# A mixture-of-experts trunk on one core: the busiest expert taken once, behind the job loop, with 192 slots

## Chip, cores and metric

One core of one Trainium2 chip runs the whole program. The time is device microseconds of one execution; the kernel before took 1822.37 us (median of 3 runs, 1821.16 to 1823.04).

## What is computed

Two layers on 256 tokens and 16 meta tokens, width 1024. Each layer mixes tokens (attention, convolution, pooling, gates), then comes a feed-forward part: dense in layer 0, and in layer 1 eight experts of which each token takes two:

```python
logits = (hf @ w_router) + b_router
top_v, top_i = lax.top_k(logits, 2)
gates = jax.nn.softmax(top_v, axis=-1)
combine = jnp.sum(jax.nn.one_hot(top_i, 8) * gates[..., None], axis=1)
for e in range(8):
    y = swiglu(hf, w_e_gate[e], w_e_up[e], w_e_down[e])   # (silu(h@wg) * (h@wu)) @ wd, inner width 3584
    out = out + combine[:, e:e + 1] * y
```

All of it is float32. Evaluated on the reference's inputs, the router gives the eight experts 65, 146, 51, 41, 53, 68, 32 and 88 tokens. Only tokens 16 and later are returned.

## The kernel before

**Precision.** A product of float32 numbers is made of three products of rounded ones: ScalarE (ACT) rounds a weight block into `w_hi` (L1308), VectorE (DVE) makes the rest `w_lo` (L1702), and the activations have a high and a low part too. `split_matmuls` (L1010) then issues high x high, low x high and high x low, each a matmul with 128 columns of activations held and 512 columns of weights moving.

**Jobs.** Up to the router the program is straight code. From the router's counts VectorE works out how many jobs there are: one for each expert, and one more for an expert with more than 128 tokens (L1714 to L1736; `n_jobs` and `job_table`, in which a job has its expert and which 128 of that expert's tokens it takes). Then every engine runs a loop over the jobs (L656, L741, L1043, L1299, L1745). The engines keep in step by semaphores alone; the order on each is the order of the code.

**One job.** The expert's weights are 42 blocks of 1 MB (gate, up and down, in the order of `expert_sequence`, L21). SyncE (SP) loads them into a ring `raw` of 7 blocks and waits for the block's `lo_ready` before it fills its place again (L659). The inner width goes in 7 groups `i` of 512: `product("g", i)` and `product("u", i)` make gate and up, two blocks each; VectorE forms the hidden values `ehid` (L1765); `turn(i)` transposes them (L1057), ScalarE and VectorE split the result (`act_hi`, `act_lo`); `down(i)` multiplies by two down blocks (L1076). On TensorE (PE) the calls stand as g(i), turn(i-1), u(i), down(i-1), so that what a turn waits for was made one product earlier. A block is 12 matmuls, a job 504.

**Rows in and out.** The tokens of the next job are gathered from DRAM by an indirect DMA of GpSimd (POOL) into `xrow` (L746) and transposed by `turn_rows` (L1066). The result is scaled into `ytok` by ScalarE (L1330) and added to the rows of the output by an indirect DMA that accumulates (L751); both DMAs follow a small `held` instruction (L737). Slots without a token go to spare rows behind the output's 256. The last round of the loop works on blocks that nobody needs: it loads, rounds and splits 3 blocks (`AHEAD`) past the end.

Of the kernel before, what the change touches and what calls it, by code (L numbers as in the profile page):

```python
# [15 lines left out]
P = 128  # L16
BANK = 512
# [70 lines left out]
def trunk_program(nc, shapes, h0, constants, norm_ffn, w_in, w_attn_o, w_conv_o, w_pool_o, w_out, w_ff_gate, w_ff_up,  # L88
# [87 lines left out]
    MAX_JOBS = EXPERTS + 2 * SEQ // (P + 1)  # L176
    TABLE = MAX_JOBS + 1

# [40 lines left out]
    SPARE, N_OUT = P, 3  # L219
# [3 lines left out]
    with ctx:  # L223
# [19 lines left out]
        iota_f = sb("iota_f", [P, SLOTS])  # L243
# [36 lines left out]
        n_jobs = sb("n_jobs", [P, 2], I32)  # L280
# [22 lines left out]
        base = -(-nc.sbuf_base // 32) * 32  # L303
        top = {}

        def at(plan, name, shape, dt=F32, over=None):

            start = top.get(plan, base) if over is None else where[over]
            where[name] = start
            top[plan] = max(top.get(plan, base), -(-(start + 4 * int(np.prod(shape[1:]))) // 32) * 32)  # L310
            return nc.alloc_sbuf_tensor_at(name, shape, dt, offset=start)
# [43 lines left out]
        iota_i = rms[:, 1, 0:SLOTS].bitcast(I32)  # L355
# [18 lines left out]
        jobf = at("experts", "jobf", [P, 2, TABLE])  # L374
# [82 lines left out]
        y_taken = sem("expert_result_scaled")  # L457
        hi_ready = sem("high_part_ready")
# [161 lines left out]
        def _(sp):  # L620
# [29 lines left out]
            sp.dma_start(xs_rows[SEQ:SEQ + SPARE, :], xrow[:, :]).then_inc(s_xs, 16)  # L650
# [4 lines left out]
            last = sp.value_load(n_jobs[0:1, 1:2], min_val=EXPERTS - 1, max_val=MAX_JOBS - 1)  # L655
            with sp.Fori(0, last) as job:  # L656
# [9 lines left out]
            for b in range(RAW, EB + AHEAD):  # L666
                sp.wait_ge(lo_ready, last * EB + (b - RAW + 1))
                expert_block(EXPERTS - 1, b % EB)
# [4 lines left out]
        def _(pool):  # L673
# [6 lines left out]
            pool.iota(iota_i, pattern=[[1, SLOTS]], base=0, channel_multiplier=0).then_inc(consts, 1)  # L680
# [44 lines left out]
            pool.dma_start(out[SEQ:SEQ + SPARE, :], xrow[:, :]).then_inc(s_out, 16)  # L725
# [6 lines left out]
            jobs = pool.value_load(n_jobs[0:1, 0:1], min_val=EXPERTS, max_val=MAX_JOBS)  # L732
# [5 lines left out]

            pool.tensor_tensor(held[:, :], spare[:, 0:1], spare[:, 1:2], ALU.add).then_inc(held_step, 1)

            with pool.Fori(0, jobs) as job:  # L741
# [10 lines left out]
                                        compute_op=ALU.add).then_inc(s_out, 16)  # L752
            pool.wait_ge(s_out, jobs * 16 + 16 * N_OUT)
            pool.wait_ge(held_step, jobs * 2 + 1)
# [4 lines left out]
        def _(pe):  # L759
# [279 lines left out]
            turn_slots(psum[3])  # L1039
            pe.wait_ge(routed, 3)  # L1040
            jobs = pe.value_load(n_jobs[0:1, 0:1], min_val=EXPERTS, max_val=MAX_JOBS)

            with pe.Fori(0, jobs) as job:  # L1043
# [60 lines left out]
                down(FB - 1)  # L1104


        @block.scalar
        def _(act_e):
# [188 lines left out]
            jobs = act_e.value_load(n_jobs[0:1, 0:1], min_val=EXPERTS, max_val=MAX_JOBS)  # L1297
            a_(silu_warm[:, 0:1], ones[:, 0:1], ACT.Silu)
            with act_e.Fori(0, jobs) as job:  # L1299
# [28 lines left out]
                for half in range(2):  # L1328
                    wait_split_used(act_e, job, EB - 1)
                    a_(ytok[:, half * BANK:(half + 1) * BANK], psum[6 + half][:, :], ACT.Copy, scale=gate_now[:, 0:1]).then_inc(y_taken, 1)  # L1330


        @block.vector
        def _(dve):
# [307 lines left out]
            for t in (cum, jobf):  # L1642
                steps.did(v.memset(t[:, :, :], 0.0))
            dve.wait_ge(ss_ready, 2)
# [39 lines left out]
            def select(e, part):  # L1684

                for j in range(2):
                    v.tensor_scalar(psel[:, j, :], iota_f[:, bass.ds(part * P, P)], pos[:, j, bass.ds(e, 1)], mask[:, j, bass.ds(e, 1)],
# [26 lines left out]
            steps.did(v.tensor_scalar(cum[:, 0, EXPERTS:], bank[:, 2 * EXPERTS:3 * EXPERTS], float(P), 1.0, ALU.is_gt, ALU.add))  # L1714
# [7 lines left out]
            low_part(0, 1)  # L1722
            for n in range(3):
# [3 lines left out]
            v.tensor_copy(n_jobs[:, 0:1], cum[:, 3, 2 * EXPERTS - 1:])  # L1727
            v.tensor_scalar(n_jobs[:, 1:2], cum[:, 3, 2 * EXPERTS - 1:], -1.0, None, ALU.add).then_inc(routed, 1)
# [5 lines left out]
            steps.did(v.tensor_tensor(jobf[:, 1, 1:], jobf[:, 0, 1:], jobf[:, 0, 0:TABLE - 1], ALU.is_equal))  # L1734
            steps.settle()
            v.tensor_copy(job_table[:, :, :], jobf[:, :, :]).then_inc(routed, 1)  # L1736
# [5 lines left out]
            dve.wait_ge(routed, 3)  # L1742
            jobs = dve.value_load(n_jobs[0:1, 0:1], min_val=EXPERTS, max_val=MAX_JOBS)

            with dve.Fori(0, jobs) as job:  # L1745
# [8 lines left out]
                for i in range(FB + 1):  # L1754
# [11 lines left out]
                    if i == SLOTS_AT - 2:  # L1766
# [13 lines left out]
                low_parts(EB + AHEAD - 1)  # L1780

# [30 lines left out]
```

## Time and profile before

| | |
|---|---|
| runs | 1821.16, 1822.37, 1823.04 us |
| the profiled execution | 1822.11 us, of which the span of the profile is 1820.3 us |
| TensorE busy | 1756.1 us (96%) |
| VectorE, ScalarE, GpSimd busy | 1372.5, 1150.0, 337.9 us |
| moved by DMA | 514.13 MB |
| mean granted TensorE clock | 0.98 of full |

The profile counts an engine as busy while an instruction of it runs. Its chain of waits goes back from the last instruction, at each step to what released it. A row's releaser is the semaphore event that came last. The job loop runs from 728 to 1807 us of the span; what comes ahead of it is the two layers up to the router.

### The profile page before, as it was taken

What the parts mean: (1) busy time and instruction counts of PE and PEld (TensorE: products, weight loads), DVE (VectorE), ACT (ScalarE), POOL (GpSimd) and SP (SyncE); (2) the same over time, 40 slices, a digit from 0 to 9 for tenths busy, and PEclk for the clock granted to TensorE, in tenths of its full rate; (3) what the DMA queues carried; (4) which work ended last, traced back from release to release, by engine and by line L of the source; (5) the groups of instructions that cost most, each with busy time, mean ns of one, the idle gap of its engine ahead of it and who ended that gap; (6) DMA issues with size and microseconds to landing.
All of it is one profiled execution on the core that took longest, in us unless ns stands there. A gap on an engine that the chain in (4) does not pass through costs nothing.

```text
span 1820.3 us, 26241 instructions
## 1 busy us (share of the span) xinstructions
PE 1756.1 (96%) x9882; PEld 1531.7 (84%) x9882; DVE 1372.5 (75%) x1330; ACT 1150.0 (63%) x1057; POOL 337.9 (19%) x130
## 2 busy tenths in 40 slices
PE   7989989999898998999999999999999999999997
PEld 6988979999898888888888888888888888888885
DVE  7963653450597365988888888888888888888887
ACT  4565443443445543777777777777777777777775
POOL 0335227778012520010000100101001001010010
PEclk9999989999999998999999999999999999999998
DMA  6532435554454236999999999999999999999994
GB/s 224 177 116 93 140 117 161 163 183 165 146 171 139 94 138 246 356 385 357 383 388 372 376 363 394 376 357 388 381 374 379 361 396 369 369 385 382 374 388 173
DMA packets 144254, 514.13 MB, mean 282 GB/s; under 512 B 8208, under 2 KB 81984, under 8 KB 95424
## 3 DMA queue, kind: packets, MB, share of 16 engines
q1 hardware_dynamic: 140208, 498.80, 73.0%
q0 software_dynamic: 3984, 14.45, 2.8%
q8 instruction: 44, 0.72, 0.2%
q14 instruction: 18, 0.15, 0.0%
HBM read 505.34 MB, written 7.88 MB: 282 GB/s over the span
## 4 chain that ended last, share of the span: by engine, by line
PE 91%; DVE 5%; ACT 2%; issue 1%; DMA 0%; POOL 0%; ACTq 0%; POOLq 0%; DVEq 0%
PE bank L1018 57%; PE bank L771 24%; PE bank L972 3%; PE bank L1063 2%; DVE bank L1489 1%; ACT w_hi L1117 1%; PE bank L881 1%; DVE w_lo L1362 1%; PE bank L786 1%; PE bank L904 1%; PE bank L905 1%; PE bank L814 0%; DVE gates L1584 0%; PE bank L1073 0%; DMA out_y<-ytok,slot_now 0%
## 5 line engine op out<-in xcount | busy, mean ns | idle before, releaser
L1702 DVE TENSOR_TENSOR w_lo<-raw,w_hi 128x2048 fp32r<-128x2048 f32 x381 | 867.3, 2290 | 117.7 <-ACT w_hi L1308 117.4
L1308 ACT ACTIVATE w_hi<-raw 128x2048 fp32r<-128x2048 f32 x378 | 727.8, 1925 | 212.6 <-PE bank L1018 212.6
L1018 PE MATMUL bank<-w_hi,xg_hi 128*128 128x512 f32 x1008 | 400.1, 397 | 1.2 <-DVE xg_lo L1709 1.2
L1018 PE MATMUL bank<-w_hi,xg_lo 128*128 128x512 f32 x1008 | 394.5, 391 | 0.0
L771 PE MATMUL bank<-hn_hi,w_hi 128*128 128x272 f32 (+1 forms) x1152 | 348.7, 303 | 22.8 <-DVE hn_lo L1386 8.6
L771 PE MATMUL bank<-hn_lo,w_hi 128*128 128x272 f32 (+1 forms) x1152 | 339.1, 294 | 0.0
L771 PE MATMUL bank<-hn_hi,w_lo 128*128 128x272 f32 (+1 forms) x1152 | 338.6, 294 | 0.0
L699 POOL TENSOR_TENSOR w_lo<-raw,w_hi 128x2048 fp32r<-128x2048 f32 (+1 forms) x53 | 240.2, 4552 | 240.4 <-ACT w_hi L1117 240.4
L1018 PE MATMUL bank<-w_lo,xg_hi 128*128 128x512 f32 x1008 | 272.0, 392 | 0.0
L771 PEld LDWEIGHTS bank<-hn_hi,w_hi 128*128 128x128 f32 x1152 | 225.5, 196 | 31.0 <-issue 19.3
L771 PEld LDWEIGHTS bank<-hn_lo,w_hi 128*128 128x128 f32 x1152 | 226.2, 196 | 0.5
L771 PEld LDWEIGHTS bank<-hn_hi,w_lo 128*128 128x128 f32 x1152 | 225.7, 196 | 0.0
L1018 PEld LDWEIGHTS bank<-w_lo,xg_hi 128*128 128x128 f32 x1008 | 189.6, 188 | 41.7
L1018 PEld LDWEIGHTS bank<-w_hi,xg_hi 128*128 128x128 f32 x1008 | 189.7, 188 | 40.0 <-issue 1.2
L1018 PEld LDWEIGHTS bank<-w_hi,xg_lo 128*128 128x128 f32 x1008 | 189.8, 188 | 39.1
L1117 ACT ACTIVATE w_hi<-raw 128x2048 fp32r<-128x2048 f32 (+1 forms) x92 | 173.7, 1890 | 69.2 <-PE bank L972 36.9
L737 POOL TENSOR_TENSOR held<-spare 128x1 f32<-128x1 f32 x18 | 26.9, 1496 | 1017.1 <-ACT ytok L1330 526.7
L1018 PE MATMUL bank<-w_hi,act_hi 128*128 128x512 f32 x504 | 199.5, 396 | 0.0
L1018 PE MATMUL bank<-w_hi,act_lo 128*128 128x512 f32 x504 | 197.4, 392 | 0.0
L1018 PE MATMUL bank<-w_lo,act_hi 128*128 128x512 f32 x504 | 156.0, 391 | 0.0
L1362 DVE TENSOR_TENSOR w_lo<-raw,w_hi 128x2048 fp32r<-128x2048 f32 x39 | 88.9, 2282 | 38.9 <-ACT w_hi L1117 38.9
L1018 PEld LDWEIGHTS bank<-w_lo,act_hi 128*128 128x128 f32 x504 | 94.7, 188 | 21.3
(269 smaller groups left out, 1749.9 us busy)
## 6 DMA issues: line engine op xcount, KB each, us to landing
raw<-in_w_e SPq DMA_DIRECT2D x381, 1024.0 KB, 7.1
raw<-in_w_in SPq DMA_DIRECT2D x42, 1024.0 KB, 5.0
raw<-in_w_ff_gate SPq DMA_DIRECT2D x11, 1024.0 KB, 5.3
raw<-in_w_ff_up SPq DMA_DIRECT2D x11, 1024.0 KB, 5.3
raw<-in_w_ff_down SPq DMA_DIRECT2D x10, 1024.0 KB, 4.9
raw<-in_w_out SPq DMA_DIRECT2D x8, 1024.0 KB, 4.8
raw<-in_w_attn_o SPq DMA_DIRECT2D x4, 1024.0 KB, 5.0
fbm<-f_rows POOLq DMA_DIRECT2D x2, 1088.0 KB, 6.6
```

The costliest lines, as they stand in the source:

```text
L699: pool.tensor_tensor(block_shape(w_lo, n % SPLIT, n), block_shape(raw, n % RING, n), block_shape(w_hi, n % SPLIT, n).bitcast(F32), ALU.sub ...
L737: pool.tensor_tensor(held[:, :], spare[:, 0:1], spare[:, 1:2], ALU.add).then_inc(held_step, 1)
L771: mm = nc.tensor.matmul(bank[:, t0:L], w_part[:, kt, c0:c0 + P], x, start=(kt == 0 and n == 0), stop=(kt == kts - 1 and n == 2))
L786: mm = nc.tensor.matmul(bank[:, 0:L], ones[:, :], sq[:, kt, :], start=(kt == 0), stop=(kt == KD - 1))
L881: mm = nc.tensor.matmul(bank[0:n, c0:c0 + keys], qkT[b:b + HD, i, a:a + n], qkT[b:b + HD, QT + i, 0:keys], start=True, stop=True)
L972: mm = nc.tensor.matmul(banks[d][:, 0:L], w_part[:, kt, d * P:(d + 1) * P], x[:, f, :], start=(f == 0 and n == 0), stop=(f == FT - 1 and n ...
L1018: mm = nc.tensor.matmul(bank[:, :], lhs, w[:, k, c:c + BANK], start=(first and n == 0), stop=(last and n == total - 1))
L1063: tr = nc.tensor.transpose(psum[3][:, f * P:(f + 1) * P], ehid[:, f * P:(f + 1) * P], ident[:, :])
L1117: a_(block_shape(w_hi, n % SPLIT, n), block_shape(raw, n % RING, n), ACT.Copy).then_inc(block_high, 1)
L1308: a_(w_hi[:, b % SPLIT, :], raw[:, b % RAW, :], ACT.Copy).then_inc(hi_ready, 1)
L1362: v.tensor_tensor(block_shape(w_lo, n % SPLIT, n), block_shape(raw, n % RING, n), block_shape(w_hi, n % SPLIT, n).bitcast(F32), ALU.subtra ...
L1702: v.tensor_tensor(w_lo[:, b % SPLIT, :], raw[:, b % RAW, :], w_hi[:, b % SPLIT, :].bitcast(F32), ALU.subtract).then_inc(lo_ready, 1)
```

## The change

It takes the busiest expert out of the loop. That expert's first 128 tokens and up to 64 more go through its weights together, once, in code of its own behind the loop; the job table skips it (it keeps a job in the loop only for tokens beyond 192), and its entry stands at the table's end. Expert 0 can't be chosen, since its blocks are loaded before the counts are known.

The 64 more tokens are held in TensorE as 128 columns: 64 high parts and 64 low parts (`xg_c`, `act_c`). So `more_matmuls` needs two matmuls for what takes three otherwise, w_hi and w_lo, each against both parts. High and low products come out in different rows of the result, and are added later: for gate and up by a float32 matmul with two stacked identities (`twice`), which also transposes; for down by copying rows 64 to 127 (`y_c`) and adding them. Behind the loop a block thus has 12 + 8 matmuls. Each group has one more pair of products, copies of ScalarE and VectorE for them, and 8 float32 matmuls in `turn_last`; the order on TensorE is g(i), u(i), first half of down(i-1), turn(i), second half of down(i-1). The two scatters at the end, of 128 and of 64 slots, wait for the loop's scatters but not for each other. The loads past the end are gone. The buffers placed by `at` begin at multiples of 128 bytes, not of 32; with that the weight ring begins at byte 90368 of a partition, before at 89408.

```diff
     AHEAD, SLOTS_AT = 3, 3
-    MAX_JOBS = EXPERTS + 2 * SEQ // (P + 1)
+    MORE = P // 2
+    MIN_JOBS, MAX_JOBS = EXPERTS - 1, EXPERTS - 1 + 2 * SEQ // (P + 1)
...
-        base = -(-nc.sbuf_base // 32) * 32
+        LINE = 128
+        base = -(-nc.sbuf_base // LINE) * LINE
...
@@ SyncE
+            e = sp.value_load(job_table[0:1, 0, bass.ds(jobs, 1)], min_val=0, max_val=EXPERTS - 1)
+            for b in range(RAW, EB):
+                sp.wait_ge(lo_ready, jobs * EB + (b - RAW + 1))
+                expert_block(e, b)
...
@@ GpSimd, ahead of the loop and behind it
+            pool.wait_ge(slots_c, 3)
+            pool.indirect_dma_start(xrow_c[:, :], None, xs_rows[:, :], bass.IndirectOffsetOnAxis(slot_from_c[:, 0:1], 0)).then_inc(s_gather_c, 16)
...
+            pool.wait_ge(y_taken, jobs * 2 + 4)
+            pool.wait_ge(s_out, jobs * 16 + 16 * N_OUT)
+            hold_for(jobs * 2 + 1)
+            pool.indirect_dma_start(out[:, :], bass.IndirectOffsetOnAxis(slot_now[:, 0:1], 0), ytok[:, :], None,
+                                    compute_op=ALU.add).then_inc(s_out, 16)
+            pool.wait_ge(y_taken_c, 2)
+            pool.wait_ge(s_out, jobs * 16 + 16 * N_OUT)
+            hold_for(jobs * 2 + 2)
+            pool.indirect_dma_start(out[:, :], bass.IndirectOffsetOnAxis(slot_to_c[:, 0:1], 0), xrow_c[:, :], None,
+                                    compute_op=ALU.add).then_inc(s_out, 16)
...
@@ TensorE, ahead of the loop and behind it
+            pe.wait_ge(sel_c, 3)
+            for j in range(2):
+                mm = nc.tensor.matmul(psum[1][:, 0:4], psel_c[:, j, :, :], ids[:, j, 0:4], start=(j == 0), stop=(j == 1))
...
+            def more_matmuls(bank, terms, w_h, w_l, first, last):
+                n, total = 0, 2 * len(terms)
+                for w in (w_h, w_l):
+                    for x, k, c in terms:
+                        mm = nc.tensor.matmul(bank[:, :], x, w[:, k, c:c + BANK], start=(first and n == 0), stop=(last and n == total - 1))
...
+            def turn_last(i):
+                pe.wait_ge(hid_done, jobs * FB + (i + 1))
+                for f in range(4):
+                    tr = nc.tensor.transpose(psum[0][:, f * P:(f + 1) * P], ehid[:, f * P:(f + 1) * P], ident[:, :])
+                tr.then_inc(turn_done, 1)
+                pe.wait_ge(gate_taken_c, i + 1)
+                pe.wait_ge(up_taken_c, i + 1)
+                for n, t in enumerate((gate_c, up_c)):
+                    for f in range(4):
+                        c = (4 * n + f) * MORE
+                        mm = nc.tensor.matmul(psum[1][:, c:c + MORE], t[:, f * P:(f + 1) * P], twice[:, :], start=True, stop=True)
...
+            pe.wait_ge(s_gather_c, 16)
+            for k in range(KD):
+                tr = nc.tensor.transpose(psum[3][:, k * MORE:(k + 1) * MORE], xrow_c[0:MORE, k * P:(k + 1) * P], ident[0:MORE, 0:MORE])
...
+            for i in range(FB):
+                if i > 0:
+                    pe.wait_ge(turn_ready, jobs * FB + i)
+                    pe.wait_ge(hid_done_c, i)
+                product_last("g", i, psum[0], psum[1])
+                product_last("u", i, psum[2], psum[3])
+                if i > 0:
+                    down_last(i - 1, 0)
+                turn_last(i)
+                if i > 0:
+                    down_last(i - 1, 1)
+            for h in range(2):
+                down_last(FB - 1, h)
...
@@ ScalarE, behind the loop, in each group
+                high_parts_last(min(epos["u", i, 1] + 3, EB - 1))
+                act_e.wait_ge(turn_done, jobs * FB + (i + 1))
+                a_(act_hi[:, i % 2, :], psum[0][:, :], ACT.Copy).then_inc(turn_high, 1)
...
@@ VectorE, between the counts and the loop
+            steps.did(v.max(most[:, :], counts[:, 1, :]))
+            steps.did(v.tensor_scalar(counts[:, 2, :], counts[:, 0, :], float(P), 1.0, ALU.is_gt, ALU.add))
+            steps.settle()
+            steps.did(v.max_index(most_at[:, :], most[:, :], counts[:, 1, :]))
...
```

Three places on the engines, as the built programs have them (a row is line, instruction, output<-inputs, size; x4 is four alike; TENSOR_LOAD reads a number of the job table into a register, ISA and REGISTER_ALU compute what a wait or an address needs). First VectorE between the job table and the low parts `xg_lo` of the first job's tokens, which TensorE waits for. Before:

```order
L1732 TENSOR_REDUCE jobf<-cmp 128x12
L1734 TENSOR_TENSOR jobf<-jobf 128x11
L1736 CAST job_table<-jobf 128x24
L1709 TENSOR_TENSOR xg_lo<-bank,xg_hi 128x512 x2
L1693 COPY slot_sums<-bank 128x3
```

With the change:

```order
L1932 SCALAR_TENSOR_TENSOR job_table<-jobf 128x12
L1935 TENSOR_LOAD n_jobs
L1935 ISA x2
L1936 ISA
L1936 TENSOR_LOAD job_table
L1936 ISA x2
L1939 ISA
L1939 TENSOR_SCALAR psel_c<-iota_f,pos,mask 128x128
L1939 ISA
L1939 TENSOR_SCALAR psel_c<-iota_f,pos,mask 128x128
L1941 REGISTER_ALU
L1941 COPY ids<-comb 128x2
```

The pair of `xg_lo` now follows behind the last of these rows: two register loads and three instructions stand ahead of it, besides those that find the busiest expert further up.

Second TensorE around the first turn of a job. Before, the end of g(1), turn(0) and the start of u(1):

```order
L1018 MATMUL bank<-w_hi,xg_lo 128x512
L1018 MATMUL bank<-w_lo,xg_hi 128x512 x4
L1059 ISA
L1063 MATMUL bank<-ident,ehid 128x128 x4
L1046 REGISTER_ALU
L1018 MATMUL bank<-w_hi,xg_hi 128x512
```

With the change, behind the loop, the end of u(0), turn(0) and the start of g(1):

```order
L1178 MATMUL bank<-w_hi,xg_c 128x512 x4
L1178 MATMUL bank<-w_lo,xg_c 128x512 x4
L1197 ISA
L1199 MATMUL bank<-ident,ehid 128x128 x4
L1206 MATMUL bank<-twice,gate_c 128x64 x4
L1206 MATMUL bank<-twice,up_c 128x64 x4
L1186 REGISTER_ALU
L1080 MATMUL bank<-w_hi,xg_hi 128x512
```

The first turn stood one whole product behind the values that it turns; now it stands directly behind the product that gives them, and the next product directly behind it. From the second turn on half a down product stands on either side.

Third GpSimd at the end. Before, the loop's last rows and what follows:

```order
L737 TENSOR_TENSOR held<-spare 128x1
L751 DMA out_y<-ytok,slot_now 384x1024
L741 REGISTER_ALU
L741 COMPARE_AND_BRANCH
L753 ISA
L754 ISA
L755 TENSOR_TENSOR held<-spare 128x1
```

With the change:

```order
L786 TENSOR_TENSOR held<-spare 128x1
L808 DMA out_y<-ytok,slot_now 512x1024
L785 REGISTER_ALU
L786 TENSOR_TENSOR held<-spare 128x1
L813 DMA out_y<-xrow_c,slot_to_c 512x1024
L815 REGISTER_ALU
L816 REGISTER_ALU
L817 TENSOR_TENSOR held<-spare 128x1
```

A second `held` and a second scatter stand between the first scatter and the wait for both.

## Rows read from the trace of the kernel before

**Rows 1.** The page: busy time and share; busy tenths, 40 slices.

```profile
PE 1756.1 (96%) x9882; PEld 1531.7 (84%) x9882; DVE 1372.5 (75%) x1330; ACT 1150.0 (63%) x1057; POOL 337.9 (19%) x130
...
PE   7989989999898998999999999999999999999997
```

**Rows 2.** Busy us of each engine in one stretch of the loop, clock, DMA.

```profile
core 0: us, PE busy (x) PEld busy (x) DVE busy (x) ACT busy (x) POOL busy (x), PEclk, DMA share, GB/s
...
942.00:1054.00 112.00, 112.00 (x512) 92.30 (x511) 98.78 (x63) 83.82 (x59) 7.45 (x4) 1.00 0.97 377
```

**Rows 3.** The chain of waits, end of the program: start us, us, what.

```profile
1785.85 2.75 PE bank L1018 x12
1788.60 0.44 PE bank L1063 x4
...
1800.48 0.87 PE bank L1073 x8
...
1809.38 0.59 ACT ytok L1330
...
1811.34 5.92 DMA out_y<-ytok,slot_now
```

**Rows 4.** Line L1073, once a job: ns min/median/max, first and last start.

```profile
L1073 PE MATMUL bank<-ident,xrow x72: 272/273/273, 841.5 to 1801.1; 128*128 128x128 f32 x72
```

**Rows 5.** Waits of SP's queue, 830 to 1800 us: total, times, longest.

```profile
SPq L638 <- DVE w_lo L1702: 763.2, 337, 3.3
```

**Rows 6.** Groups of instructions: busy us, mean ns; idle before, releaser.

```profile
L1702 DVE TENSOR_TENSOR w_lo<-raw,w_hi 128x2048 fp32r<-128x2048 f32 x381 | 867.3, 2290 | 117.7 <-ACT w_hi L1308 117.4
L1308 ACT ACTIVATE w_hi<-raw 128x2048 fp32r<-128x2048 f32 x378 | 727.8, 1925 | 212.6 <-PE bank L1018 212.6
...
L1765 DVE TENSOR_TENSOR ehid<-bank,esilu 128x512 f32<-128x512 f32 x63 | 43.0, 683 | 0.0
```

**Rows 7.** Timeline of TensorE ahead of the loop: start, us, instructions.

```profile
709.62 3.71 PE L995 MATMUL bank<-wrg,hT 128*128 128x8 f32 x32
...
727.90 0.49 PE L1018 MATMUL bank<-w_hi,xg_hi 128*128 128x512 f32 x1 [1.15 <-DVE xg_lo L1709]
```

**Rows 8.** Timelines of VectorE and SP, router to loop.

```profile
715.16 0.18 DVE L1661 CAST mif<-mi 128x16 f32<-128x16 uint32 x1
715.37 0.23 DVE L1664 TENSOR_SCALAR oh<-iota_f,mif 128x8 f32<-128x8 f32 x1
...
724.50 0.18 DVE L1736 CAST job_table<-jobf 128x24 int32<-128x24 f32 x1
...
727.07 0.69 DVE L1709 TENSOR_TENSOR xg_lo<-bank,xg_hi 128x512 fp32r<-128x512 f32 x1 [1.09 <-ACT xg_hi L1293]
...
726.51 6.68 SPq L638 DMA_DIRECT2D raw<-in_w_e  x3
```

**Rows 9.** Timelines, start of the second job: TensorE, ScalarE, VectorE.

```profile
847.85 0.40 PE L1018 MATMUL bank<-w_hi,xg_hi 128*128 128x512 f32 x1
...
849.88 1.24 ACT L1330 ACTIVATE ytok<-bank,gate_now 128x512 f32<-128x512 f32 x2
...
850.01 2.29 DVE L1702 TENSOR_TENSOR w_lo<-raw,w_hi 128x2048 fp32r<-128x2048 f32 x1 [0.45 <-ACT w_hi L1308]
```

**Rows 10.** Stretches around a wait of TensorE; columns as in rows 2.

```profile
585.00:587.50 2.50, 0.03 (x1) 0.00 (x0) 2.43 (x5) 0.00 (x0) 1.21 (x1) 1.00 0.48 141
587.50:590.00 2.50, 0.07 (x1) 0.10 (x2) 1.60 (x7) 2.06 (x7) 0.00 (x0) 0.56 1.03 341
590.00:594.50 4.50, 4.50 (x22) 4.35 (x23) 1.22 (x5) 4.09 (x9) 0.00 (x0) 0.50 0.11 37
...
726.50:727.50 1.00, 0.25 (x3) 0.16 (x2) 0.43 (x1) 0.84 (x3) 0.00 (x0) 1.00 0.03 8
```

**Rows 11.** Timelines of ScalarE and GpSimd at the end.

```profile
1806.90 1.91 ACT L1308 ACTIVATE w_hi<-raw 128x2048 fp32r<-128x2048 f32 x1 [0.83 <-PE bank L1018]
...
1810.19 0.99 POOL L737 TENSOR_TENSOR held<-spare 128x1 f32<-128x1 f32 x1 [58.49 <-ACT ytok L1330]
1811.34 1.60 POOL L751 DMA_INDIRECT out_y<-ytok,slot_now  x1 [0.15 <-issue]
```

**Rows 12.** Timeline of TensorE in layer 1's gates, neighbouring input tiles.

```profile
579.04 0.28 PE L771 MATMUL bank<-hn_hi,w_lo 128*128 128x256 f32 x1
579.16 0.28 PE L771 MATMUL bank<-hn_hi,w_hi 128*128 128x256 f32 x1
...
579.51 0.28 PE L771 MATMUL bank<-hn_hi,w_hi 128*128 128x256 f32 x1
```

More of the change, by code:

```diff
@@ L279, in trunk_program @@
         job_table = sb("job_table", [P, 2, TABLE], I32)
-        n_jobs = sb("n_jobs", [P, 2], I32)
+        n_jobs = sb("n_jobs", [P, 1], I32)
+        counts = sb("counts", [P, 4, EXPERTS])
+        most = sb("most", [P, 8])
+        most_at = sb("most_at", [P, 8], U32)
+        busiest = sb("busiest", [P, 8])
+        past_end = sb("past_end", [P, 1])
+        twice = sb("twice", [P, MORE])
+        slot_sums_c = sb("slot_sums_c", [P, 4])
+        slot_gap_c = sb("slot_gap_c", [P, 2])
+        spare_c = sb("spare_c", [P, 2])
+        slot_from_c = sb("slot_from_c", [P, 1], U32)
+        slot_to_c = sb("slot_to_c", [P, 1], U32)
         small = {n: sb(n, [P, 2]) for n in ("ss", "sms", "srt", "srs", "gap", "pexp", "pden", "pr0", "pr1")}
@@ L309, in at @@
             where[name] = start
-            top[plan] = max(top.get(plan, base), -(-(start + 4 * int(np.prod(shape[1:]))) // 32) * 32)
+            top[plan] = max(top.get(plan, base), -(-(start + 4 * int(np.prod(shape[1:]))) // LINE) * LINE)
             return nc.alloc_sbuf_tensor_at(name, shape, dt, offset=start)
@@ L654, in _ @@
             sp.wait_ge(routed, 3)
-            last = sp.value_load(n_jobs[0:1, 1:2], min_val=EXPERTS - 1, max_val=MAX_JOBS - 1)
-            with sp.Fori(0, last) as job:
+            jobs = sp.value_load(n_jobs[0:1, 0:1], min_val=MIN_JOBS, max_val=MAX_JOBS)
+            with sp.Fori(0, jobs) as job:
                 e0 = sp.value_load(job_table[0:1, 0, bass.ds(job, 1)], min_val=0, max_val=EXPERTS - 1)
@@ L731, in _ @@
             pool.wait_ge(s_out, N_OUT * 16)
[L732 removed]
+            jobs = pool.value_load(n_jobs[0:1, 0:1], min_val=MIN_JOBS, max_val=MAX_JOBS)
             def hold_for(count):
@@ new lines, in down_last @@
+            def down_last(i, h):
+                if h == 0:
+                    pe.wait_ge(turn_ready, jobs * FB + (i + 1))
+                    pe.wait_ge(act_ready_c, i + 1)
+                    if i == 0:
+                        pe.wait_ge(y_taken, jobs * 2 + 2)
+                b = epos["d", i, h]
+                pe.wait_ge(lo_ready, jobs * EB + (b + 1))
+                parts = weight_rows(w_hi, b), weight_rows(w_lo, b)
+                first, last = i == 0 and h == 0, i == FB - 1 and h == 1
+                for half in range(2):
+                    mm = split_matmuls(psum[6 + half], [(act_hi[:, i % 2, f * P:(f + 1) * P], act_lo[:, i % 2, f * P:(f + 1) * P], f - 2 * h, half * BANK)
+                                                        for f in range(2 * h, 2 * h + 2)], *parts, first, last)
+                if last:
+                    mm.then_inc(down_done, 1)
+                for half in range(2):
+                    mm = more_matmuls(psum[4 + half], [(act_c[:, i % 2, f, :], f - 2 * h, half * BANK) for f in range(2 * h, 2 * h + 2)],
+                                      *parts, first, last)
+                mm.then_inc(split_used, 1)
@@ L1107, in _ @@
+            for h in range(2):
+                down_last(FB - 1, h)
         @block.scalar
@@ L1643, in _ @@
                 steps.did(v.memset(t[:, :, :], 0.0))
+            steps.did(v.memset(counts[:, 1, 0:1], -1.0))
+            v.tensor_tensor(twice[:, :], ident[:, 0:MORE], ident[:, MORE:P], ALU.add).then_inc(twice_ready, 1)
             dve.wait_ge(ss_ready, 2)
@@ L1783 @@
+            low_parts_last(EB - 1)
+            for half in range(2):
+                dve.wait_ge(y_half_c, half + 1)
+                v.scalar_tensor_tensor(xrow_c[0:MORE, half * BANK:(half + 1) * BANK], psum[4 + half][0:MORE, :], slot_sums_c[0:MORE, 3:4],
+                                       y_c[0:MORE, half, :], ALU.mult, ALU.add).then_inc(y_taken_c, 1)
 _INS = ["h0", "small", "norm_ffn", "w_in", "w_attn_o", "w_conv_o", "w_pool_o", "w_out", "w_ff_gate", "w_ff_up", "w_ff_down", "w_e"]
```

189 lines of the change are left out of this document (163 added, 26 removed).

## Prediction

> **What bounds the kernel now.** I read the page's busy shares first: TensorE is busy 96% of the span, and in the right half of its row of tenths without a gap [rows 1]. The busy time by stretch says it more sharply: in 112 us of the job loop TensorE is busy 112.00 us at the full clock, VectorE 98.78 [rows 2]. The chain of waits then shows what the time is made of: at the end of the program it runs through TensorE's matmuls alone, 12 of them in 2.75 us, which is 0.229 us each, 4 transposes in 0.44, 8 in 0.87 [rows 3]. The loop is bound by TensorE. SP's queue waits for VectorE to free a buffer 337 times [rows 5], so the weights come early, and what a DMA gains or loses inside the loop costs nothing.
>
> A job is read from a line that occurs once in each: the first transposes of gathered rows start at 841.5 us, the last at 1801.1, eight jobs later [rows 4]: 119.95 us a job. Of it 504 matmuls x 0.229 = 115.4; the other 4.5 are transposes and the few small matmuls. The 381 splits of line L1702 [rows 6] are 9 x 42 + 3, so there are nine jobs: one expert has more than 128 tokens. By the counts it has 146, under 192.
>
> **The change, part by part.**
>
> *The last pass in place of two jobs.* The loop runs 7 jobs instead of 9: -2 x 119.95 = -239.9 us. Behind it comes the pass of 42 blocks x 20 matmuls = 840. They have the shapes of rows that exist (128 columns held, 512 moving), so 840 x 0.229 = 192.4. In each of 7 groups come 4 transposes, 0.44, and 8 float32 matmuls of 64 columns. The trace has no such shape at the full clock; float32 matmuls of 8 columns stand as two records each, 32 records in 3.71 us [rows 7], 0.116 a record, and a transpose of 128 columns costs 0.44 / 4 = 0.11 [rows 3]. 64 columns lie between, so 16 records x 0.116 = 1.86 (0.11 would give 1.76). Seven times 2.30 is 16.1. The 8 transposes of gathered rows at the start cost at most the 0.87 of those in a job.
>
> Then the waits in the pass. At its start TensorE needs `xg_c` after its first 12 matmuls: 0.87 + 2.75 = 3.6 us after the loop's end. ScalarE has a split and `ytok` to finish, up to 849.88 + 1.24 when the job began at 847.85, and VectorE a split up to 850.01 + 2.29, 4.45 us after the job's start [rows 9]; the low part adds 0.68 (as `ehid`, the same 128x512 from PSUM, [rows 6]). So 5.1 against 3.6: a wait of 1.5 us. In group 0 nothing stands between u(0), the turn and g(1). The turn waits for `ehid`, 0.68 and the semaphores, 1.0 in all. Then g(1) waits for `act_lo` and `hid_c`, which on VectorE stand behind a split whose high part can't start before u(0) ends: 1.93 + 2.29 [rows 6], 0.68 and about 0.4 for half the width, with hand-overs 5.6 us after u(0), while TensorE is through at 1.0 + 0.44 + 1.86 = 3.3. That is 2.3 more, 3.3 in all. From group 1 on each half of a down product covers 20 matmuls = 4.6 us on either side of the turn, more than these chains: no wait, and without that cover each group would pay the 3.3. ScalarE and VectorE have in a group 6 splits of 1.93 or 2.29 and under 3.5 us of copies each, 17 of TensorE's 29.8 us. The pass: 192.4 + 16.1 + 0.9 + 1.5 + 3.3 = 214.2, or **-25.7** against two jobs. The two waits can lie between 0 and twice my figure, as the queues fall.
>
> *Ahead of the loop.* VectorE gets eight instructions in five dependent steps that find the busiest expert, then three more for the table, two register loads, and three to select the extra rows. A dependent small step takes 0.2 us (715.16 to 715.37, [rows 8]); with the second instructions of a step I count 1.35 + 0.3, and 0.7 for the last three. For a register load no row stands alone. SP passes from the table's end, 724.68, to its first block, 726.51, over two of them and a branch [rows 8], so one is under 0.9; from below, 0.1. I take 0.5, in the middle, since SP's stretch holds more than loads. In all 3.4. VectorE now reaches the first `xg_lo` at 728.2; the second began at 727.07, after a wait of 1.09 for ScalarE [rows 8], so part of the delay was waiting time. It ends at 729.5 for 727.76: 1.7 us later, and TensorE with it. The small chain for the extra slots, behind the third split, adds 0.2 once. **+1.9**, bounds 1.0 and 4.0.
>
> SP's queue starts its first new block 1.6 us later, with 7 blocks in the ring: nothing. GpSimd's extra zeroing DMA and gather lie beside 100 us of other work: nothing.
>
> *The end.* Before, after the last matmul ScalarE first splits a block that nobody needs, 1.91 us [rows 11], then scales `ytok`; then `held`, 1.37 us from `ytok`'s end at 1809.97 [rows 3] to the scatter at 1811.34, and 5.92 until it has landed [rows 3]. Now the first scatter's part is done while TensorE works on the last 8 matmuls. After them come two copies and two additions, 2.1 us, `held` and the issue, 1.4, and 5.92, but GpSimd is at the first scatter's issue (1.60, [rows 11]) until 2.5 us after the last matmul, so about 3.8 + 5.92 for the former 4.5 + 5.92. **-0.5** with a little for two scatters at once; if they fully share, +3; at best -1.
>
> *Alignment.* In layer 1's gates [rows 12] stand neighbouring input tiles of 272 columns, 1088 bytes apart, so they lie alternately on and 64 bytes beside a multiple of 128, and each matmul starts 0.12 us after the last. I take nothing.
>
> *The clock.* A wait of 4.9 us in the layer-1 attention lets the granted clock fall to 0.50, and TensorE works 4.5 us at half of it before it rises: 2.3 us lost [rows 10]. A wait of 1.15 us ahead of the loop leaves it at 1.00 [rows 7, 10]. Group 0 has 3.3 us of waits within 5.6 us, with only small matmuls between, nearer to the first. I take one fall, **+2.3**, bounds 0 and three falls, 6.9.
>
> Sum, against the profiled execution's 1822.1 us (0.3 under the median of the runs): 1822.1 - 25.7 + 1.9 - 0.5 + 2.3 = **1800.1 us**. The Trainium skill (TensorE: Matmul & The Clock Gate, Part 1: The HAM clock gate) says that the slow clock is the default and activity is what releases it, which speaks against a pass with new waits. The trace agrees for the long wait and shows none like group 0's. With no fall the sum is 1797.8. The same page (section Wait — 56ns, not 53.3ns?) gives 215.7 ns between warm matmuls of 512 columns; the trace has 229. By the page's figure the pass would gain 23.4, an estimate, and the sum be 1802.4; the measurement decides.
>
> **The rivals.**
>
> *Waits in every group.* If the order on ScalarE or VectorE lets each group stall as group 0 does, each further group costs 3.3 + 2.3: 6 x 5.6 = 33.6, so 1833.7 us, slower. It decides where the chain from the turn to `hid_c` outgrows the 4.6 us of half a down product: a split queued ahead of each `act_lo` (4.2 us) is the danger. Against it: that split's input is freed when u(i) ends, a whole half down product ahead of the turn, so it is over by then. The price turns to a loss from about four such groups.
>
> *The operands' place matters.* If starts off a multiple of 128 bytes are what makes 229 ns of 512 columns at 2.4 GHz (213), the 4368 matmuls of loop and pass save 16 ns each, 70 us: 1730. The even distances speak against it [rows 12].
>
> *The job count does not fall.* Were the busiest expert over 192, or the table not to skip it, the loop would run 8 jobs and the pass come on top: 1800 + 120 = 1920. The 146 tokens exclude the first.
>
> *The gain is eaten around the pass.* Leaving the loop, scatters in turn and register loads at their upper ends, all clock falls: up to 1814.
>
> **How the numbers follow.** The forecast's own case gets 0.88: 1800.1, and its bounds fill the range. Waits in every group 0.04, alignment 0.02, job count 0.01, eaten gain above the range 0.05. Low end: 1822.1 - 25.7 - 2.4 (half the waits) + 1.0 - 1.0 + 0 = 1794. High end: pass with twice the waits, 4.8 more, and the upper ends of the rest reach 1814; I stop at 1808, since they need not come together. A measurement of this kernel tells 0.2%, 3.6 us, from no change: faster by more 0.94, within 0.01, slower 0.05.
>
> **What would show it.** 8 x 42 = 336 splits by VectorE, TensorE at 100% in 7 jobs of 119.95; a pass of about 214 us between the loop's end and the last matmul, with waits of 1 to 3 us at its start and in group 0 only; the first job starting 1.9 us later; both scatters in flight together; the clock at 0.50 once, in group 0. Waits of TensorE in groups 1 to 6 would make the prediction wrong, as would a changed distance of matmuls.

## The result, and the profile after

| | before | changed |
|---|---|---|
| median of the runs, us | 1822.7 (1821.16 to 1824.77) | 1811.07 (1810.64 to 1814.65) |
| profiled execution, its span | 1822.11, 1820.3 | 1810.64, 1808.9 |
| ratio, 95% interval | | 0.9936 [0.9922, 0.9951] |

The change gains 11.6 us where 22.3 were forecast (1822.4 - 1800.1), and the time lies above the range. The page of the changed kernel looks as expected (busy shares and tenths, as [rows 1]):

```profile
PE 1741.2 (96%) x9786; PEld 1509.2 (83%) x9786; DVE 1275.7 (71%) x1302; ACT 1062.5 (59%) x1014; POOL 331.8 (18%) x128
...
PE   7989989999899997999999999999999999999997
```

The number of splits says that the work is the expected one: 336 by VectorE, so seven jobs and the pass (groups, as [rows 6]).

```profile
L1882 DVE TENSOR_TENSOR w_lo<-raw,w_hi 128x2048 fp32r<-128x2048 f32 x336 | 767.2, 2291 | 173.4 <-ACT w_hi L1451 98.9
```

What is lost shows in two views. The line that occurs once a job (as [rows 4]) stands 121.63 us apart, (1574.1 - 844.3) / 6, where it stood 119.95 apart by the same count:

```profile
L1140 PE MATMUL bank<-ident,xrow x56: 270/272/273, 844.3 to 1574.1; 128*128 128x128 f32 x56
```

This count, the prediction's and that of all expectations, runs from the first of one job's eight transposes to the last of another's, seven transposes too far: 0.10 us a job too many over eight jobs and 0.13 over six. From first to first a job took (1800.32 - 841.47) / 8 = 119.86 us and takes (1573.31 - 844.32) / 6 = 121.50 (timelines of TensorE: start, us, instructions; the first two rows from before, the others from the changed kernel):

```profile
841.47 1.03 PE L1073 MATMUL bank<-ident,xrow 128*128 128x128 f32 x8
...
1800.32 1.04 PE L1073 MATMUL bank<-ident,xrow 128*128 128x128 f32 x8
```

```profile
844.32 1.03 PE L1140 MATMUL bank<-ident,xrow 128*128 128x128 f32 x8
...
1573.31 1.03 PE L1140 MATMUL bank<-ident,xrow 128*128 128x128 f32 x8
```

The jobs named with the experiments are in the longer count, to be set beside the expectations; the table by distance has those from first to first.

And the busy time by stretch (columns as in [rows 2]) has TensorE busy through the loop at the full clock, as before, but with 503 instructions in the 112 us that held 512. The third row is the pass, from the loop's end to the last matmul:

```profile
942.00:1054.00 112.00, 112.00 (x503) 91.22 (x502) 98.40 (x63) 82.17 (x56) 7.50 (x4) 1.00 0.95 366
728.80:1579.90 851.10, 851.08 (x3809) 692.46 (x3809) 744.28 (x473) 623.75 (x423) 54.36 (x28) 1.00 0.96 370
1579.90:1796.90 217.00, 212.80 (x989) 173.71 (x988) 113.58 (x79) 95.43 (x81) 2.78 (x3) 1.00 0.49 174
```

TensorE waits for nobody in the loop, and each matmul takes longer. The chain of waits (start us, us, what) gives the size, in the last group of the pass:

```profile
1780.62 0.44 PE bank L1199 x4
1781.06 1.73 PE bank L1206 x16
...
1787.51 2.80 PE bank L1080 x12
1790.31 1.87 PE bank L1178 x8
```

12 matmuls take 2.80 us, 0.233 each, where 12 took 2.75, 0.229 [rows 3]. The transposes (0.44) are what they were.

The waits of TensorE in the pass (total, times, longest) are three and lie where they were expected:

```profile
PE bank L1080 <- DVE hid_c L2024: 1.9, 1, 1.9
PE bank L1178 <- DVE xg_c L2006: 1.3, 1, 1.3
PE bank L1199 <- DVE ehid L2018: 0.9, 1, 0.9
```

### The profile page after: what moved, and what is told of

Its sections match the earlier page's. It is cut to its first block, busy times and chain, and to the rows that moved or that the text cites. A ratio compares the mean times of both kernels' runs of the same rounds, so it can differ in the third digit from the quotient of the medians.

```text
span 1808.9 us, 25641 instructions
## 1 busy us (share of the span) xinstructions
PE 1741.2 (96%) x9786; PEld 1509.2 (83%) x9786; DVE 1275.7 (71%) x1302; ACT 1062.5 (59%) x1014; POOL 331.8 (18%) x128
## 4 chain that ended last, share of the span: by engine, by line
PE 90%; DVE 5%; ACT 2%; issue 2%; DMA 0%; POOL 0%; DVEq 0%; POOLq 0%; ACTq 0%
PE bank L1080 52%; PE bank L833 24%; PE bank L1178 4%; PE bank L1034 3%; PE bank L1130 1%; DVE bank L1667 1%; ACT w_hi L1260 1%; PE bank L943 1%; DVE w_lo L1540 1%; DVE gates L1762 1%; PE bank L1206 1%; PE bank L848 1%; PE bank L966 1%; PE bank L967 1%; PE bank L876 0%
## 5 line engine op out<-in xcount | busy, mean ns | idle before, releaser
L1882 DVE TENSOR_TENSOR w_lo<-raw,w_hi 128x2048 fp32r<-128x2048 f32 x336 | 767.2, 2291 | 173.4 <-ACT w_hi L1451 98.9
L1451 ACT ACTIVATE w_hi<-raw 128x2048 fp32r<-128x2048 f32 x294 | 564.5, 1920 | 178.0 <-PE bank L1080 178.0
L1080 PE MATMUL bank<-w_hi,xg_hi 128*128 128x512 f32 x896 | 357.8, 399 | 2.6 <-DVE hid_c L2024 1.9
L1080 PE MATMUL bank<-w_hi,xg_lo 128*128 128x512 f32 x896 | 353.3, 394 | 0.0
L1080 PE MATMUL bank<-w_lo,xg_hi 128*128 128x512 f32 x896 | 244.2, 394 | 0.0
L1080 PEld LDWEIGHTS bank<-w_hi,xg_hi 128*128 128x128 f32 x896 | 168.9, 189 | 40.6 <-issue 2.8
L1080 PEld LDWEIGHTS bank<-w_lo,xg_hi 128*128 128x128 f32 x896 | 168.7, 188 | 39.7
L1080 PEld LDWEIGHTS bank<-w_hi,xg_lo 128*128 128x128 f32 x896 | 168.9, 188 | 37.4
L1080 PE MATMUL bank<-w_hi,act_hi 128*128 128x512 f32 x448 | 178.6, 399 | 0.0
L1080 PE MATMUL bank<-w_hi,act_lo 128*128 128x512 f32 x448 | 176.7, 394 | 0.0
L1540 DVE TENSOR_TENSOR w_lo<-raw,w_hi 128x2048 fp32r<-128x2048 f32 x39 | 88.9, 2283 | 38.9 <-ACT w_hi L1260 38.8
L1482 ACT ACTIVATE w_hi<-raw 128x2048 fp32r<-128x2048 f32 x39 | 74.7, 1915 | 61.5 <-PE bank L1178 61.5
```

The source lines that it names most:

```text
L1080: mm = nc.tensor.matmul(bank[:, :], lhs, w[:, k, c:c + BANK], start=(first and n == 0), stop=(last and n == total - 1))
L1451: a_(w_hi[:, b % SPLIT, :], raw[:, b % RAW, :], ACT.Copy).then_inc(hi_ready, 1)
L1482: a_(w_hi[:, b % SPLIT, :], raw[:, b % RAW, :], ACT.Copy).then_inc(hi_ready, 1)
L1540: v.tensor_tensor(block_shape(w_lo, n % SPLIT, n), block_shape(raw, n % RING, n), block_shape(w_hi, n % SPLIT, n).bitcast(F32), ALU.subtra ...
L1882: v.tensor_tensor(w_lo[:, b % SPLIT, :], raw[:, b % RAW, :], w_hi[:, b % SPLIT, :].bitcast(F32), ALU.subtract).then_inc(lo_ready, 1)
```

## The experiments

The buffers that `at` places begin 64 bytes past a multiple of 256 in the kernel before and on one in the changed kernel. `w_hi` and `w_lo`, TensorE's moving operands in the job loop, are the first buffers that the kernels place, and not by `at`; `w_hi` begins at byte 16512 of a partition, and both at 128 past a multiple of 256, in both kernels. The held operands of the loop (`xg_hi`, `xg_lo`, `act_hi`, `act_lo`) are placed by `at`.

**All placed buffers elsewhere.** In the first four kernels theory P said that the place of the buffers sets the distance of the matmuls, Q that something else in the new program does, R that of all buffers the weight ring alone counts. (In later ones R stands for another theory, told there.)

after_at64 puts the placed buffers back to 64:

```diff
-        LINE = 128
-        base = -(-nc.sbuf_base // LINE) * LINE
+        LINE = 32
+        base = -(-nc.sbuf_base // 128) * 128 + 64
```

> The changed kernel, its placed buffers all beginning 64 bytes past a multiple of 256, as they did before, instead of on one; nothing else differs. Theory P (place): the loop's matmuls went from 0.229 to 0.2325 us apart because of where the buffers begin. Then a job falls from 121.6 to 119.95 us, 7 x 1.65 + 840 x 0.0035 = 14.5 us in all, and the time to 1796.6. Theory Q (program): the distance comes from the longer program or from the loop's changed code, and the time stays 1811. Theory R (ring alone, the target of the DMAs): as P here.

Measured: 1801.17 us, ratio to before 0.9884 [0.9867, 0.99]; a job 120.0. The job is P's; the time is 4.6 us above P's figure. Its profile has two falls of the granted clock that the changed kernel's has not, and begins the loop 1.4 us later (both below, at the clock and ahead of the loop).

before_at0 is the other half: the kernel before, with its buffers on multiples of 256.

```diff
-        base = -(-nc.sbuf_base // 32) * 32
+        base = -(-nc.sbuf_base // 256) * 256
...
-            top[plan] = max(top.get(plan, base), -(-(start + 4 * int(np.prod(shape[1:]))) // 32) * 32)
+            top[plan] = max(top.get(plan, base), -(-(start + 4 * int(np.prod(shape[1:]))) // 128) * 128)
```

> The kernel before, its placed buffers all beginning on a multiple of 256 bytes as in the changed one; nothing else differs. Theory P: 9 jobs x 1.65 = 14.9 us more, 1837.6. Theory Q: no change, 1822.7. Theory R: as P here.

Measured: 1837.43, ratio 1.0082 [1.0066, 1.0099]. A kernel with none of the change's work is slowed by its place alone. Its once-a-job line gives (1815.4 - 842.7) / 8 = 121.6 us:

```profile
L1073 PE MATMUL bank<-ident,xrow x72: 270/272/273, 842.7 to 1815.4; 128*128 128x128 f32 x72
```

Its stretch of the loop holds the 503 instructions of the changed kernel:

```profile
942.00:1054.00 112.00, 112.00 (x503) 91.25 (x502) 97.92 (x63) 82.07 (x57) 7.51 (x4) 1.00 0.97 370
```

after_ring_at0 leaves the weight ring on a multiple of 256 and moves all else to 64:

```diff
-        LINE = 128
-        base = -(-nc.sbuf_base // LINE) * LINE
+        LINE = 32
+        base = -(-nc.sbuf_base // 128) * 128
...
-        top["mixers"] = top["ffn"] = base + 4 * RING * HB
+        top["experts"] += 64
+        top["mixers"] = top["ffn"] = base + 4 * RING * HB + 64
```

> The changed kernel with the weight ring raw alone on a multiple of 256 bytes and every other placed buffer 64 bytes past one. Theory P in the form that the operands TensorE reads from the placed buffers decide: 1796.6, as with all at 64. Theory R, that the ring's place decides (reads of ScalarE and VectorE, writes of the DMAs): 1811. Theory Q: 1811.

Measured: 1799.88, ratio 0.9877 [0.9861, 0.9894]; a job 120.0. So not the ring. after_at96 has `LINE = 32` alone, by which the buffers fall 96 past a multiple of 128:

> The changed kernel with the rule of placing put back to multiples of 32 bytes, so that the buffers begin 96 bytes past a multiple of 128. Theory P gives no number for this place; it must differ from 1811 unless 0 and 96 happen to be alike. Theory Q: 1811.

Measured: 1823.07, ratio 0.9997 [0.9986, 1.0008]; a job 122.55. At this place the whole gain of the change is gone. P stands, Q falls.

**Which buffers.** held_at0 is after_at64 with the four held buffers alone back on multiples of 256, held_at192 with 128 in place of the 192 and the 64:

```diff
+        top["experts"] += 192
         xg_hi = at("experts", "xg_hi", [P, D], F32R)
...
+        top["experts"] += 64
         cum = at("experts", "cum", [P, 4, 2 * EXPERTS])
```

> After_at64 with one thing moved back: the four buffers of TensorE's held operands in the loop (xg_hi, xg_lo, act_hi, act_lo) start again at multiples of 256 bytes of a partition, everything else stays 64 bytes past such a multiple. Theory H, the place of the held operands sets the distance of the matmuls: a job of 121.6 us instead of 120.0, so 1801.2 + 6 x 1.6 and about as much again in the 128-slot half of the pass: 1811 to 1812.5. Theory S, another of the placed buffers does it (xrow, ehid, esilu, ytok, psel): job 120.0, 1801 to 1802.

> After_at64 with only the four held buffers moved to 192 bytes past a multiple of 256. Theory H with a period of 128 bytes: nothing changes, job 120.0, 1801. Theory H with a period of 256 bytes: a job of 121 to 123 us, 1807 to 1820. Theory S: 1801.

Measured: 1814.96 and 1816.99, ratios 0.9962 [0.9948, 0.9976] and 0.9965 [0.9951, 0.9978]; jobs 121.83 and 122.12. Moving the four held buffers alone brings the slow matmuls back, so S falls; a period of 128 bytes falls with held_at192. after_wpad moves the other side: 64 bytes stand ahead of `w_hi` in the changed kernel, which move `w_hi`, `w_lo` and the small buffers behind them, and the placed buffers stay on multiples of 256:

```diff
+        pad_w = sb("pad_w", [P, 16])
         w_hi = sb("w_hi", [P, SPLIT, HB], F32R)
...
-        base = -(-nc.sbuf_base // LINE) * LINE
+        base = -(-nc.sbuf_base // 256) * 256
```

> The changed kernel with an unused tensor of 64 bytes ahead of w_hi: the moving operands w_hi and w_lo (and the small tables behind them) start 64 bytes further, the held ones stay at multiples of 256. Theory H (the place of the held operands by itself): job 121.6, 1811. Theory R (only the distance between held and moving operands counts): job 120.0, 1800 to 1802.

Measured: 1819.02, ratio 0.9981 [0.9972, 0.9991]; a job 122.12. Neither expectation came. H had nothing to move here, and R as I had written it took a shift of the moving operands for the same shift of the held ones, with the wrong sign. With the sign right, the moving operands 64 up with the held ones at 0 is the distance of held_at192, and the job is the same to 0.02 us. I kept R in this form: what counts is the distance from the start of the moving to that of the held operands, modulo 256.

**The distance.** wpad_held64 and wpad_held128 are after_at64 with the pad of after_wpad and the held buffers 64 and 128 past a multiple of 256 (`top["experts"] += 768` and `+= 832` ahead of `xg_hi`); held_at128 and held_at32 are after_at64 with only the held buffers elsewhere (`+= 64` and `+= 224` there). In all but wpad_held64 a second step behind `act_lo` puts the buffers that follow back to 64.

> After_at64 with the unused tensor of 64 bytes ahead of w_hi: the moving operands 64 bytes further, the held ones still 64 past a multiple of 256 (and 320 past one of 1024, as in after_at64). Theory H (the held operands' own place, period 256): job 120.0 us, 1801. Theory R (the distance from moving to held operands modulo 256, which is now that of the changed kernel): job 121.6 to 121.9, 1813 to 1816.

> As wpad_held64, with the four held buffers another 64 bytes further, 128 past a multiple of 256: the distance from moving to held operands is again that of after_at64. Theory R: job 120.0, 1801 to 1803. Theory H: whatever held_at128 gives, since the held operands stand there at the same place.

> After_at64 with only the four held buffers at 128 past a multiple of 256 and the moving ones where they were. Theory H: the same job as wpad_held128. Theory R: a distance not yet seen, and not the 120.0 of wpad_held128; by its neighbours 121 to 123 us, 1808 to 1822.

> After_at64 with only the four held buffers at 32 past a multiple of 256, between the places of the changed kernel (job 121.6) and of after_at64 (120.0). Theories H and R alike: 119.5 to 121.6, 1797 to 1811; it tells whether 64 is the best place or only a better one.

Measured: wpad_held64 1812.32, 0.9947 [0.9929, 0.9964], a job 121.63; wpad_held128 1799.68, 0.9867 [0.9851, 0.9883], 120.0; held_at128 1794.47, 0.9842 [0.9826, 0.9858], 119.12; held_at32 1819.9, 0.9978 [0.9968, 0.9987], 122.12. H falls twice: the held operands of wpad_held64 stand where those of after_at64 do, and its job is 1.6 us longer; those of the next two stand alike and differ by 0.9. R gave the jobs of the first two to 0.1 us. It missed the other two: for held_at128 I took the neighbours for a bound and it is faster than all, and held_at32 is slower than both of its neighbours in place.

**Distance 0.** after_w256 is the changed kernel with `w_hi` and `w_lo` on multiples of 256 too; after_all128 and before_all128 are the changed kernel and the one before with all placed buffers at 128, where `w_hi` is.

```diff
+        pad_w = sb("pad_w", [P, 32])
         w_hi = sb("w_hi", [P, SPLIT, HB], F32R)
...
-        base = -(-nc.sbuf_base // LINE) * LINE
+        base = -(-nc.sbuf_base // 256) * 256
```

> The changed kernel with an unused tensor of 128 bytes ahead of w_hi, so that w_hi and w_lo too start at multiples of 256 bytes, as all placed buffers do: distance 0 at another place than in held_at128. Theory R: job 119.1 us, 1794 to 1795.5. If the held operands' own place had a part in held_at128: job 120 to 121.6, 1800 to 1811.

> The changed kernel with all placed buffers at 128 past a multiple of 256, where w_hi and w_lo stand without padding: distance 0 also for xg_c and act_c of the pass and for the products of the layers. Theory R for the loop and the pass: job 119.1, and the pass's 336 matmuls at the extra slots some 0.002 us each shorter than in held_at128: 1793.5 to 1794.5. If the layers' products react to the distance as well, the first loop matmul comes at another time than 729 by more than 1 us.

> The kernel before with its placed buffers at 128 past a multiple of 256. Theory R: job 119.1, 9 x 0.85 off 1822.5: 1814 to 1815.5; beside after_all128 this gives the change without its place, which by the steps of the prediction is 20 to 22 us.

Measured: 1791.05, 0.9827 [0.981, 0.9843]; 1794.07, 0.9838 [0.982, 0.9856]; 1813.51, 0.995 [0.9934, 0.9967]; a job 119.1 in each. In after_w256 the stretch of the loop holds 515 instructions:

```profile
942.00:1054.00 112.00, 112.00 (x515) 92.85 (x514) 98.92 (x63) 84.19 (x60) 7.43 (x4) 1.00 0.98 385
```

In its chain of waits, 12 matmuls of the pass take 2.72 us, 0.227 each:

```profile
1766.02 2.72 PE bank L1081 x12
1768.74 1.81 PE bank L1179 x8
```

The mean durations of the layers' products don't follow the place: 301 and 293 ns in before_all128, 302 and 293 in after_at96, 303 and 294 before. But these means can't tell. The input tiles there lie 1088 bytes apart, which is 4 x 256 + 64, so at any place the tiles go through four distances, 64 bytes from one to the next, and the mean over them stays. Tile by tile the products do react: with 272 columns, at the full clock, the three matmuls of one of the tiles 1 to 7 take 380.2 to 381.6 ns from end to end where the tile stands at distance 128 and 375.3 to 379.5 elsewhere (means of 102 or 103 products, from the records of the trace). The slow tiles move with the place: 3 and 7 in the kernel before, 4 in before_at0, 2 and 6 in before_all128. The loop's start, 732.28 in after_all128, tells nothing of this: ring_serial and after_ring_at0, alike up to the last scatter, begin the loop at 732.07 and 729.32.

By distance, the jobs (from the first start of the once-a-job line in the first job to that in the last, through 6 or 8):

| held - moving, modulo 256 | us a job |
|---|---|
| 0 | held_at128 118.99, after_w256 118.97, after_all128 118.97, before_all128 118.99 |
| 192 | before 119.86, after_at64 119.86, after_ring_at0 119.86, ring_serial 119.86, wpad_held128 119.88 |
| 128 | changed 121.50, before_at0 121.50, wpad_held64 121.50, held_at0 121.71 |
| 64 | held_at192 121.98, after_wpad 122.00 |
| 160 | held_at32 121.99 |
| 96 | after_at96 122.42 |

Modulo 512 before_all128 stands at 0 and the rest of its row at 256, before_at0 at 384 and changed and wpad_held64 at 128, and their jobs are alike. The pass of held_at192 has two distances side by side: 12 matmuls at the moved buffers (distance 64) take 2.80 us, 0.233 each, and 8 at `xg_c` or `act_c` (192) 1.83 to 1.85, 0.230 each. The times of whole programs are less steady than the jobs: wpad_held64, wpad_held128, after_w256 and before_all128 came 0.5 to 3 us below the expected ranges and held_at0 2.5 above; the loop's start and the falls of the clock differ from one execution to the next.

**Both scatters at once.** ring_serial is after_ring_at0 with the second scatter waiting for the first to land:

```diff
             pool.wait_ge(y_taken_c, 2)
-            pool.wait_ge(s_out, jobs * 16 + 16 * N_OUT)
+            pool.wait_ge(s_out, jobs * 16 + 16 * (N_OUT + 1))
```

> After_ring_at0 with the second of the two last scatters waiting until the first has landed. If issuing both at once is what saves the end: the second is issued at the landing of the first instead of 1.0 us behind it, and the time rises by most of a landing, 3 to 5 us, to 1803 to 1805. If the last landing sets the end anyway: 1799.9.

Measured: 1804.2, ratio 0.9897 [0.988, 0.9913], 4.3 us over after_ring_at0 (3.6 by the ratios, as the two ran on different chips); in the profiles the stretch from the last matmul to the end is 16.5 us for 12.1. The chain of waits now has both transfers, one behind the other:

```profile
1788.92 6.18 DMA out_y<-ytok,slot_now
...
1795.90 5.99 DMA out_y<-xrow_c,slot_to_c
```

## Why the prediction was wrong, step by step

**The step that failed is "Alignment: I take nothing".** It read the place off the layers' gates [rows 12]: 0.12 us from matmul to matmul on either kind of tile. That row is given to 0.01 us. The layers' products differ by their tile's place by 1 to 2 ns a matmul, as seen above, which such a row can't show, and the loop's by 3.3 ns, which makes 1.64 us a job. The changed place costs seven jobs 7 x (121.50 - 119.86) = 11.5 us. In the pass it costs about 3.0: its 216.9 us (1579.94 to 1796.88) stand against 215.5 in after_ring_at0 (1570.25 to 1785.74), of which 1.6 are a fall of the clock. The prediction itself names "a changed distance of matmuls" as what would make it wrong, but its sum has no term for it. The rival "The operands' place matters" had the cause and the wrong sign: it expected a gain from the multiples of 128.

That the change itself is worth about what the other steps said is seen where both kernels stand at one distance: at 192, 1821.95 against 1799.88 and 1801.17, a gain of 21 to 22 us; at 0, 1813.51 against 1794.07 (19.4) and 1791.05 (22.5); at 128, 1837.43 against 1811.07 (26.4). The forecast was 22.3. At 128 two jobs more are slowed (3.3), but so is the pass (3.0). By the profiles it is the clock that sets the 26.4 apart: those of before_at0 and the changed kernel have no fall in loop and pass, which together take 25.7 us less (1093.8 against 851.0 + 217.0); after_ring_at0 has two, and gains 22.6 there over the kernel before (1079.0 against 840.9 + 215.6). So the closeness at 192 and 0 is in part luck: two falls for one and a later start stand against an end that gains more.

**The loop and the pass.** Seven jobs and 840 matmuls were right, and so is the place of the waits, at the start and in group 0 only. At the old distance the pass is 213.9 without its clock fall, for 214.2. Inside it two terms were off: the 16 records of the float32 matmuls take 1.73 us, not 1.86, and the waits are 1.3 at the start (1.5 said) and 2.8 in group 0 (3.3 said). With these the terms add up to 212.6, so 1.3 us stand in no term, and the near hit is luck too. The chain in group 0 is the one described: a split by ScalarE and VectorE, then `act_lo` and `hid_c`, and TensorE behind them (chain of waits, changed kernel):

```profile
1601.04 1.92 ACT w_hi L1482
1602.96 0.02 issue
1602.98 2.29 DVE w_lo L1882
1605.27 0.60 DVE act_lo L2022
1605.88 0.34 DVE hid_c L2024
1606.22 0.23 issue
1606.45 3.04 PE bank L1080 x12
```

**Ahead of the loop.** +1.9 was said, +0.9 shows (first matmul at 728.82 for 727.90 [rows 7]). A part was mis-sized: the two register loads, with the small instructions around them, hold VectorE for 1.85 us, not 1.0 (timeline of VectorE, changed kernel):

```profile
724.79 0.17 DVE L1932 SCALAR_TENSOR_TENSOR job_table<-jobf 128x12 int32<-128x12 f32 x1
726.80 0.60 DVE L1939 TENSOR_SCALAR psel_c<-iota_f,pos,mask 128x128 f32<-128x128 f32 x2 [1.85 <-issue]
```

TensorE's timeline then has only the last part of it as a wait:

```profile
728.82 0.49 PE L1080 MATMUL bank<-w_hi,xg_hi 128*128 128x512 f32 x1 [0.67 <-DVE xg_lo L1889]
```

But VectorE came to this stretch earlier in this execution: its split ahead of the counts ends at 721.71 us, before at 723.07. The loop begins at 725.87, 727.50 and 727.90 in the three profiles of the old order and between 728.16 and 732.28 in the 14 of the new one. Their medians, 727.50 and 730.25, lie 2.8 us apart: more than was said, within its bounds, and the 0.9 of this pair is an early case.

**The end.** -0.5 was said; from the last matmul to the end of the span it is 12.0 us (1796.88 to 1808.9) for 13.4 (1806.88 to 1820.3), -1.4. The second scatter is issued 2.9 us after the last matmul, not 3.8 as I counted (GpSimd's timeline):

```profile
1797.28 1.57 POOL L808 DMA_INDIRECT out_y<-ytok,slot_now  x1 [0.50 <-issue]
...
1799.82 1.55 POOL L813 DMA_INDIRECT out_y<-xrow_c,slot_to_c  x1 [0.46 <-issue]
```

The chain ends with its transfer:

```profile
1799.82 6.00 DMA out_y<-xrow_c,slot_to_c
```

It is 6.00 until the second has landed, beside the first, for 5.92 of one before [rows 3]. The same scatter alone takes 5.99 in ring_serial. So the two hardly slow each other, and one after the other costs the 4.3 us there.

**The clock.** One fall in group 0 was said, +2.3. The changed kernel's profile has none: 1.00 right behind the wait. after_ring_at0 has it there, and another at the loop's start (stretches, columns as in [rows 2]; the first of the changed kernel, the others of after_ring_at0):

```profile
1606.40:1610.20 3.80, 3.75 (x16) 3.10 (x17) 0.43 (x1) 0.26 (x1) 0.00 (x0) 1.00 0.76 276
```

```profile
730.00:733.50 3.50, 3.50 (x10) 2.70 (x9) 3.50 (x2) 0.00 (x0) 0.00 (x0) 0.52 0.46 157
...
1596.40:1600.20 3.80, 3.75 (x10) 2.95 (x11) 0.43 (x1) 0.27 (x1) 0.00 (x0) 0.57 0.71 276
```

Each costs about 3.5 x 0.48 or 3.8 x 0.43, 1.6 to 1.7 us. The same waits leave the clock up in one execution and let it fall in another, so the term is a chance of a fall at two places and not one fall at one. Of the 14 profiles of the new order 12 have a fall to 0.50 at the loop's start and 11 one in group 0; the changed kernel's alone has neither, and the three of the old order have none in the loop. In the chain of waits the fall of group 0 shows as 12 matmuls in 4.60 us behind the wait, where the changed kernel has 3.04; after_at64, held_at128, after_all128 and after_w256 have it too, with 4.32 to 4.60.

With the measured parts the sum closes: 1800.1 + 11.5 (place, jobs) + 0.2 (two jobs, read 0.10 too long each) + 2.7 (pass) - 1.0 (ahead of the loop) - 0.9 (end) - 2.3 (clock) = 1810.3, for 1810.64 of the profiled execution. The upper ends behind the prediction's range add up to 1815.1, not to 1814: 1822.1 - 25.7 + 4.8 + 4.0 + 3.0 + 6.9.

**The rivals.** Waits in every group: none in groups 1 to 6. The job count fell. The gain was eaten, but not around the pass: it went into every matmul that loop and pass make with the weights.

**What stays open.** Why the distance acts is not shown: the runs vary two starts and see the matmuls' distance. held_at0 is 0.2 us a job slower than three kernels at the same distance; of the four it alone has its other placed buffers at another place than the held ones. Why the order of the distances is 0, 192, 128, then 64, 160 and 96 is open too. In the layers' products 128 is slower than 64, in the loop 64 than 128. The transposes of a job, with `ident` moving, stay 0.109 us apart in all these kernels.

## What to carry to other kernels

A change that moves buffers has to be compared at equal places: here the place alone decides between 1791 and 1823 us for one and the same program. Where TensorE is the bound and its matmuls stand further apart than their columns ask, try a held operand that starts at the same place modulo 256 bytes as the moving one; with that the changed kernel runs at 1791.05 us, 0.9827 of the kernel before. And a row given to 0.01 us excludes no effect of 1.5% on matmuls 0.12 us apart: take the mean over many, and take it apart by the property in question, since a mean over all its values hides it.

## What was not expected of the hardware

The distance between matmuls that hold 128x128 and move 128x512 rounded float32 values (fp32r) follows the relative start of the two operands: 0.227 us at 0 bytes, 0.229 at 192, 0.233 at 128 (modulo 256), with TensorE busy without a gap at the full clock in each. The Trainium skill (TensorE: Matmul & The Clock Gate, Step-by-step: what each phase is for) says that loading the next held operand takes nothing from the running matmul's reads, since TensorE has a port for either. By that the two starts should not matter to each other; the jobs of 118.97 to 122.42 us say that in this loop they do, by up to 2.9%, and the measurement decides.
